# Two quarters of expert weights loaded during the mixer, and a refill table shifted by one place

## The edit

The room for descriptors of software DMAs is set to 256 bytes per partition, and an area `area_e` of 16 KB per partition is added. It takes (8, 0), the first quarters of step 0's halves 8 and 9, and SP issues these two DMAs inside the mixer, behind the raw units 24 and 32. The ring's table no longer has (8, 0): `place_of` puts each later pair of quarters one place earlier in the ring, so that a slot may hold the second quarter of one half and the first of the next; the refills follow the list `filled` with a distance of eight pairs. Each place has a semaphore of its own, and PE waits by quarter up to half 31. Where the quarters end and whole slots begin again, halves 32 to 37 wait for the first quarter of the pair six numbers back.

```
+    BESIDE = (STEP_UNITS - 4, STEP_UNITS - 3)
+        area_e = sb("area_e", [P, TT, D])
...
+            if m < SLOTS:
+                at = 2 * (m // 2) + r
+            elif m in BESIDE:
+                at = SLOTS
+            else:
+                at = SLOTS + 1 + 2 * ((m - STEP_UNITS) // 2) + r
+            return 2 * (at // 2 % (SLOTS // 2)) + m % 2, at % 2
...
+            ahead |= {UNITS * (N_IN - 4 + 2 * i): (m, 0) for i, m in enumerate(BESIDE)}
...
-            for both, held in refills:
-                for r in range(2):
-                    unit_used(held // STEP_UNITS, held % STEP_UNITS, r)
-                    for m in both:
-                        load_quarter(m, r)
+            filled = [(m, r) for m in range(0, SPLIT_FILLS, 2) if m not in HELD for r in range(2) if (m, r) != (BESIDE[0], 0)]
+            for i, (m, r) in enumerate(filled[SLOTS:]):
+                held, part = filled[i]
+                unit_used(held // STEP_UNITS, held % STEP_UNITS, part)
+                for n in (m, m + 1):
+                    load_quarter(n, r)
...
             for m in range(SPLIT_FILLS, LAST):
-                unit_used((m - SLOTS) // STEP_UNITS, (m - SLOTS) % STEP_UNITS)
+                if m < SPLIT_FILLS + SLOTS - 2:
+                    ahead_of = m // 2 * 2 - SLOTS + 2
+                    unit_used(ahead_of // STEP_UNITS, ahead_of % STEP_UNITS, 0)
+                else:
+                    unit_used((m - SLOTS) // STEP_UNITS, (m - SLOTS) % STEP_UNITS)
                 load_expert_unit(m, m % STEP_UNITS, m // STEP_UNITS)
...
+                if m < SPLIT_FILLS and pair[0] not in HELD:
+                    for n in pair:
+                        if n in BESIDE and m % 2 == 0:
+                            pe.wait_ge(beside_loaded[BESIDE.index(n)], 16)
+                        else:
+                            slot, part = place_of(n, m % 2)
+                            pe.wait_ge(loaded[slot][part], arrivals(n, m % 2))
...
+    nc = _bacc.Bacc("TRN2", target_bir_lowering=False, num_devices=1, dynamic_dma_scratch_size=256)
```

More of the change, by code:

```diff
@@ L237, in hybrid_layer @@
         in_low_pool = sem("in_low_pool_ready")
-        loaded = [sem(f"expert_half_loaded{i}") for i in range(SLOTS)]
+        loaded = [[sem(f"expert_{part}_loaded{i}") for part in ("half", "second_quarter")] for i in range(SLOTS)]
+        beside_loaded = [sem(f"beside_quarter_loaded{i}") for i in range(2)]
         second_rows = [sem(f"late_second_quarters_loaded{i}") for i in range(3)]
@@ L292, in hybrid_layer, with place_of, arrivals @@
         PRODUCTS_DONE = (STEP_UNITS - 1) * (PAIRS - 2) + 4 * UNITS + FT - 1
-        def arrivals(m):
-            return 16 * sum(2 if i < SPLIT_FILLS else 1
-                            for i in range(m + 1) if i not in HELD and slot_of(i) == slot_of(m))
+        def place_of(m, r):
+            assert m not in HELD and (m, r) not in [(n, 0) for n in BESIDE]
+            if m < SLOTS:
[5 more added lines that the diff above has]
+            return 2 * (at // 2 % (SLOTS // 2)) + m % 2, at % 2
+        split_places = [place_of(m, r) for m in range(SPLIT_FILLS) if m not in HELD
+                        for r in range(2) if (m, r) not in [(n, 0) for n in BESIDE]]
+        split_keys = [(m, r) for m in range(SPLIT_FILLS) if m not in HELD
+                      for r in range(2) if (m, r) not in [(n, 0) for n in BESIDE]]
+        def arrivals(m, r=0):
+            slot, part = place_of(m, r) if m < SPLIT_FILLS else (slot_of(m), 0)
+            last = split_keys.index((m, r)) if m < SPLIT_FILLS else len(split_keys) - 1
+            whole = sum(slot_of(i) == slot for i in range(SPLIT_FILLS, m + 1))
+            return 16 * (split_places[:last + 1].count((slot, part)) + whole)
         SPREAD_BANK = 6
@@ L306, in quarter_of @@
                 return (flat_d[:, 0:D], area_c[:].rearrange("p k s -> p (k s)")[:, KT * P:KT * P + D])[r]
-            return slots[slot_of(m)][:, r * D:(r + 1) * D]
+            if m in BESIDE and r == 0:
+                return area_e[:, BESIDE.index(m), :]
+            slot, part = place_of(m, r) if m < SPLIT_FILLS else (slot_of(m), r)
+            return slots[slot][:, part * D:(part + 1) * D]
         def chunk_psum(n):
@@ L377, in load_quarter @@
             def load_quarter(m, r):
-                sp.dma_start(quarter_of(m, r), half_matrix(m % STEP_UNITS, m // STEP_UNITS)[:, r * D:(r + 1) * D]).then_inc(
-                    held_loaded[HELD.index(m)] if m in HELD else loaded[slot_of(m)], 16)
+                if m in HELD:
+                    signal = held_loaded[HELD.index(m)]
+                elif m in BESIDE and r == 0:
+                    signal = beside_loaded[BESIDE.index(m)]
+                else:
+                    slot, part = place_of(m, r)
+                    signal = loaded[slot][part]
+                sp.dma_start(quarter_of(m, r),
+                             half_matrix(m % STEP_UNITS, m // STEP_UNITS)[:, r * D:(r + 1) * D]).then_inc(signal, 16)
             ahead = {UNITS * N_IN + 4 + i: at for i, at in enumerate(((2, 0), (2, 1), (7, 1), (0, 0), (0, 1), (1, 0), (1, 1)))}
+            ahead |= {UNITS * (N_IN - 4 + 2 * i): (m, 0) for i, m in enumerate(BESIDE)}
             for u in range(N_UNITS):
@@ L409, in load_expert_unit @@
             def load_expert_unit(m, j, pair):
-                sp.dma_start(slots[slot_of(m)], half_matrix(j, pair)).then_inc(loaded[slot_of(m)], 16)
+                sp.dma_start(slots[slot_of(m)], half_matrix(j, pair)).then_inc(loaded[slot_of(m)][0], 16)
             def load_again(n, j, pair):
@@ L441, in _ @@
             N_HALVES = PAIRS * STEP_UNITS
-            refills = [((m, m + 1), m - SLOTS) for m in range(SLOTS, HELD[0], 2)]
-            refills += [((m, m + 1), m - HELD[0]) for m in range(STEP_UNITS, SLOTS + STEP_UNITS, 2)]
-            refills += [((m, m + 1), m - SLOTS) for m in range(SLOTS + STEP_UNITS, SPLIT_FILLS, 2)]
-            for both, held in refills:
-                for r in range(2):
-                    unit_used(held // STEP_UNITS, held % STEP_UNITS, r)
-                    for m in both:
-                        load_quarter(m, r)
+            filled = [(m, r) for m in range(0, SPLIT_FILLS, 2) if m not in HELD for r in range(2) if (m, r) != (BESIDE[0], 0)]
[4 more added lines that the diff above has]
+                    load_quarter(n, r)
             sp.wait_ge(logits_ready, 1)
@@ L471, in load_pair @@
                         sp.dma_start(quarter_of(m + i, r), half_matrix(j + i, pair)[:, r * D:(r + 1) * D]).then_inc(
-                            loaded[slot_of(m + i)] if r == 0 else second_rows[(m - LATE) // 2], 16)
+                            loaded[slot_of(m + i)][0] if r == 0 else second_rows[(m - LATE) // 2], 16)
             unit_used(PAIRS - 2, SLOTS - 2)
@@ L820, in arrived @@
                 pair = (m // 2 * 2, m // 2 * 2 + 1)
-                if m % 2 == 0:
+                if m < SPLIT_FILLS and pair[0] not in HELD:
+                    for n in pair:
+                        if n in BESIDE and m % 2 == 0:
+                            pe.wait_ge(beside_loaded[BESIDE.index(n)], 16)
+                        else:
+                            slot, part = place_of(n, m % 2)
+                            pe.wait_ge(loaded[slot][part], arrivals(n, m % 2))
+                elif m % 2 == 0:
                     for n in pair:
@@ L825, in arrived @@
                         else:
-                            pe.wait_ge(loaded[slot_of(n)], arrivals(n))
+                            pe.wait_ge(loaded[slot_of(n)][0], arrivals(n))
                 elif LATE <= m < LATE + 6:
@@ L1959 @@
     from concourse.bass_utils import run_bass_kernel_spmd as _run
-    nc = _bacc.Bacc("TRN2", target_bir_lowering=False, num_devices=1)
+    nc = _bacc.Bacc("TRN2", target_bir_lowering=False, num_devices=1, dynamic_dma_scratch_size=256)
     arrays, args = {}, []
```

## What the kernel has to compute

```
def expert_block(args):
    tok, e = args
    xb = x_pad[tok]
    hb = jax.nn.silu(xb @ w1[e]) * (xb @ w3[e])
    return hb @ w2[e]
...
h = layer_norm(DEEPNORM_ALPHA * h + ffn, ln2_g[l], ln2_b[l])
```

## Baseline

| | before |
|---|---|
| median of 3 runs | 1291.73 us (1290.21 to 1292.29) |
| profiled execution, first to last instruction | 1290.0 us |
| PE busy | 1240.9 us, 96% |
| DVE, ACT busy | 445.6 us, 35%; 321.2 us, 25% |
| moved by DMA | 472.28 MB, mean 366 GB/s |
| moved in 50 to 250 us (mixer) | 180 to 197 GB/s in each 50 us |
| moved in 640 to 1200 us (experts) | 427 to 428 GB/s |

### One profiled run, no edit

How to read it: one execution, slowest core, us unless ns; L and a number is a source line. 1 busy time by engine, 2 the same in 40 slices (tenths; PEclk the granted TensorE clock), 3 DMA queues, 4 the chain that set the end, 5 groups by cost and what they waited for, 6 DMA issues and landing times.

```text
span 1290.0 us, 15356 instructions
## 1 busy us (share of the span) xinstructions
PE 1240.9 (96%) x6679; PEld 715.3 (55%) x6679; DVE 445.6 (35%) x635; ACT 321.2 (25%) x545; POOL 9.8 (1%) x18
## 2 busy tenths in 40 slices
PE   6999999999999999999999998999899999999997
PEld 5989989988754544444444444444443444444433
DVE  7788997755410203132130211102020211111026
ACT  6344343534331121111111111111121111111212
POOL 2000000000000000000000000000000000000000
PEclk9999999999999999999999999999999999999998
DMA  8565555597899999999999999999999999999996
GB/s 289 184 215 175 188 174 191 177 342 265 324 379 423 415 423 429 423 427 428 428 427 426 428 428 427 428 427 428 427 429 427 426 429 428 427 427 428 423 413 241
DMA packets 71000, 472.28 MB, mean 366 GB/s; under 512 B 7963, under 2 KB 8547, under 8 KB 41235
## 3 DMA queue, kind: packets, MB, share of 16 engines
q1 hardware_dynamic: 70498, 470.48, 89.9%
q10 hardware_dynamic: 432, 0.79, 0.2%
HBM read 469.14 MB, written 2.10 MB: 365 GB/s over the span
## 4 chain that ended last, share of the span: by engine, by line
PE 76%; DMA 21%; DVE 2%; SPq 0%; issue 0%; ACT 0%; DVEq 0%
PE psum L891 30%; DMA ring<-in_w_dram 19%; PE psum L647 9%; PE psum L674 9%; PE psum L813 7%; PE psum L936 6%; PE psum L610 5%; PE psum L613 2%; DMA area_g<-in_w_dram 2%; PE psum L849 2%; PE psum L850 2%; PE psum L971 1%; PE psum L878 1%; DMA area_a<-in_x_dram 1%; PE psum L790 1%; DVE area_d L1414 0%
## 5 line engine op out<-in xcount | busy, mean ns | idle before, releaser
L891 PE MATMUL psum<-ring,area_c 128*64 128x512 f32 x1504 | 338.9, 604 | 19.9 <-DMA ring<-in_w_dram 19.9
L891 PEld LDWEIGHTS psum<-ring,area_c 128*64 128x64 f32 x1504 | 109.7, 139 | 229.9 <-issue 228.8
L1256 ACT ACTIVATE area_c<-psum,gain 128x128 f32<-128x128 f32 x256 | 96.2, 456 | 294.9 <-PE psum L813 294.9
L1816 DVE TENSOR_TENSOR area_a<-area_a,psum 128x512 f32<-128x512 f32 x56 | 38.3, 684 | 358.4 <-PE psum L850 358.4
L936 PE MATMUL psum<-ring,area_d 128*64 128x512 f32 x704 | 154.8, 594 | 3.1 <-DMA ring<-in_w_dram 3.1
L1422 DVE TENSOR_TENSOR w_low<-ring,w_high 128x2048 fp32r<-128x2048 f32 x56 | 128.3, 2291 | 67.8 <-ACT w_high L1103 67.5
L1103 ACT ACTIVATE w_high<-ring 128x2048 fp32r<-128x2048 f32 x56 | 107.3, 1917 | 149.3 <-PE psum L647 43.8
L813 PE MATMUL psum<-one_hot,area_b 128*128 128x128 f32 x1024 | 124.9, 278 | 0.8 <-DVE one_hot L1743 0.8
L813 PEld LDWEIGHTS psum<-one_hot,area_b 128*128 128x128 f32 x1024 | 118.0, 192 | 13.1 <-issue 12.2
L1800 DVE TENSOR_TENSOR y_low<-psum,y_high 128x512 fp32r<-128x512 f32 x64 | 42.7, 687 | 235.4 <-ACT y_high L1265 235.4
L891 PE MATMUL psum<-slot,area_c 128*64 128x512 f32 x272 | 120.6, 595 | 1.6 <-DMA area_g<-in_w_dram 1.6
(11 more groups left out here) (224 smaller groups left out, 1075.3 us busy)
## 6 DMA issues: line engine op xcount, KB each, us to landing
ring<-in_w_dram SPq DMA_DIRECT2D x112, 2048.0 KB, 25.7
ring<-in_w_dram SPq DMA_DIRECT2D x52, 1024.0 KB, 9.6
ring<-in_w_in_dram SPq DMA_DIRECT2D x40, 1024.0 KB, 5.1
slot<-in_w_dram SPq DMA_DIRECT2D x19, 2048.0 KB, 24.9
area_g<-in_w_dram SPq DMA_DIRECT2D x19, 2048.0 KB, 29.5
ring<-in_w_out_dram SPq DMA_DIRECT2D x16, 1024.0 KB, 5.2
slot<-in_w_dram SPq DMA_DIRECT2D x10, 1024.0 KB, 9.3
area_g<-in_w_dram SPq DMA_DIRECT2D x10, 1024.0 KB, 11.2
```

The source lines that it names most:

```text
L891: mm = pe.matmul(psum[i * CAP:(i + 1) * CAP, j // UNITS, :], gathered[:, kk, i * CAP:(i + 1) * CAP], w[i][:, k, :], start=kk == 0, stop=kk ...
L1256: ins = act.activation(gathered[:, k, :], psum[:, 2 + g % 2, k % 4 * P:(k % 4 + 1) * P], ACT.Identity, scale=gain[:, 0, k:k + 1], bias=gai ...
L1816: v.tensor_tensor(area_a[:, 0, cols], area_a[:, 0, cols], psum[:, at, :], ALU.add)
```

## A guess before measuring

The experts were taken as bound by the DMA stream: -4.9 + 2.6 + 1.4 + 4.9 + 0.2 = +4.2 us on the median 1291.7 gives 1295.9, say 1296.0, range 1291.4 to 1297.6.

## On the chip

The edit hardly moved the run time (+0.37%).

The changed kernel takes 1296.34 us (median of five runs, 1294.66 to 1298.36) where the kernel before takes 1291.73. The ratio is 1.0037, 95% interval 1.0027 to 1.0048: 3.5 to 6.2 us slower. The forecast was 1296.0, slower.

A forecast was written before the change was run, and what follows sets the result against it.

The forecast's parts named there:

- The bound: Experts: bound by the DMA stream, so the end moves with its bytes or with time it stands idle.
- The mixer: Added quarters behind raw units 24 and 32: cost taken as zero, at most 3.3 us; rival of a waiting mixer 0.08.
- The ring that runs dry: Refills from (18, 1) on: one pair less queued, stream dry 2.6 us at (20, 0) and 1.4 at (22, 0).
- The switch: Quarters to whole slots: halves 32 and 33 wait for (26, 0), stream dry for 4.9 us.
- Halves 34 and 35: At the switch: they wait for (28, 0), and nothing is added; landed by 503.4 us.
- Halves 36 and 37: At the switch: they wait for (30, 0), stream dry for 0.2 us; landed by 513.4 to 513.5 us.
- the latency: Restart of an idle stream: 2.85 us from issue until it fills again, at most 3.4; the 4.2 us sum hangs on it.
- The fixed cost by the page: Skill's fixed DMA cost of about 2.0 us on the software path would make the sum 3.4 instead of 4.2 us.
- The rule on regimes: Skill's rule that interleaving several regimes may improve the time, cited for moving bytes from the experts' stream into the mixer.
- the bytes alone count: Rival: the stream does not run dry and the change gains 4.9 us, 1286.8; chance 0.08.
- Some 24 us of waits: PE's DMA waits on line 891: some 24 instead of 20 us, a sign expected in the profile after.
- A step or two earlier: Experts: PE runs out of loaded weights, and its first DMA waits come, a step or two earlier.

The follow-up runs named there:

- the experiment with the loads alone: Kernel before plus the small room for software DMAs, the added area and two unused 1 MB loads behind raw units 24 and 32: 1291.86 us, ratio 1.0000.
- the kernel with the late waits alone: Kernel before with only the waits of halves 32 to 37 as in the changed kernel: 1295.47 us, ratio 1.0032.
- the ninth place: Changed kernel with `area_e` kept in the ring as a ninth place for pairs of quarters, quarters up to half 55: 1288.28 us, ratio 0.9968.

## Afterwards

### Why the prediction was right

**The bound.** The end moved with the DMA stream. In 640 to 760 us PE already idles 5.3 us (114.66 of 120; before, 0.9), and from 1000 to 1200 us the stream is as full as before. The last DMA in the chain of waits, which PE's last pieces wait for, lands at 1230.13 + 26.04 = 1256.2 us instead of 1249.6: 6.6 us later, 4.8 without the 1.8.

```profile
1230.13 26.04 DMA area_g<-in_w_dram
```

**The mixer** was taken at zero; the experiment with the loads alone gives 1.0000. In the trace of after, raw unit 25, behind the quarter, takes 5.3 us to land where it took 5.0, and raw unit 33 at most 5.2.

**The ring that runs dry** was taken at 2.6 + 1.4 = 4.0 us. At (20, 0) the stream stood for 417.0 + 5.3 - (407.1 + 10.0) = 5.2 us between two landings of quarters 2.45 us long: dry for 2.8, forecast 2.6. The forecast went on to (22, 0) with 1.4; the trace has 420.4 + 7.7 - (417.4 + 7.4) - 2.45 = 0.85, about 0.9 us, at (20, 1), which the forecast passed over, and 428.2 + 5.8 - (420.8 + 9.8) - 2.45 = 0.95 at (22, 0). In all, the last quarters land at 481.4 - 1.8 = 479.6 us instead of 479.8. Of the 4.9 us 0.2 were left, not 0.9: dry for 4.7. The small rest is in later gaps.

**The switch** was taken at 4.9 us for halves 32 and 33. Half 32 landed at 482.8 + 8.0 = 490.8, so the stream started on it at 485.9, 4.5 us behind the last quarter's landing. That the ring was dry for 0.7 us more than forecast and the switch for 0.4 less goes together: the restart hangs on PE's event, so a stream that is done later is idle for less. Halves 34 and 35, which the forecast let through at no cost, landed 491.9 + 9.4 - (483.2 + 12.5) - 4.9 = 0.7 us later than right behind. That is not a hole, for the stream was full meanwhile, and no term of the forecast stands for it (the last section has more of its kind):

```profile
492.00:502.00 10.00, 10.00 (x42) 4.10 (x40) 5.32 (x8) 0.00 (x0) 0.00 (x0) 1.00 1.01 426
```

Halves 36 and 37, taken at 0.2, followed right behind. The sum is -4.9 + 4.7 + 4.5 + 0.7 = +5.0 us, and directly, halves 36 and 37 landed at 503.1 + 12.9 - 1.8 = 514.2 instead of 509.3: +4.9. Forecast was +4.2 with bounds of +3.9 to +4.8, the runs measured 1296.34 - 1291.73 = 4.6 us.

**The term that was too small** is the latency, 2.85 us, on which the text hung the sum. Half 32 found a dry stream, and there it was 8.0 - 4.9 = 3.1 us, in the kernel with the late waits alone 8.3 - 4.9 = 3.4: within the bounds, in their upper half. By 3.1 us half 36 would have landed at 502.7 + 3.1 + 4.9 = 510.7 us, by 3.4 at 511.0; it landed at 502.7 + 8.4 = 511.1, right behind half 35. So the latency that was too small and the late landing at half 34, which the forecast did not know of, lead to nearly the same place, and the trace does not tell them apart. The runs alone, with 3.5 to 6.2 us, do not tell 4.2 from 4.9.

**The fixed cost by the page.** By the 2.0 us that the Trainium skill (DMA: Bandwidth & Descriptors, Anatomy of one DMA) gives for the software path, the sum would have been 3.4 us, an estimate from that page's figure; no run here is of that path. The hardware path shows 2.85 us with a lone quarter and 3.1 and 3.4 with a half on a dry stream.

**The rule on regimes.** The Trainium skill (Perfetto Trace Analysis, Optimization Strategy) has it that interleaving regimes may improve the time. That held only when the ring kept as much queued as before: with eight places it gave nothing or a loss, with nine the kernel was 3.5 us faster. The rival "the bytes alone count" falls for the changed kernel and is what the ninth place makes true.

**PE.** Some 24 us of waits on the ring's DMAs were expected on its costliest line, against 19.9; the wait of after is:

```profile
PE psum L932 <- DMA ring<-in_w_dram: 22.1, 9, 2.7
```

That is half of the rise that was forecast, 2.2 us instead of 4. The rest shows as work: PE's busy time is 1246.1 us instead of 1240.9, with the same 6679 products. Behind six of these nine waits the first piece of 32 products takes 8.6 to 8.8 us instead of 7.1; before the change that is so behind four of nine, so two more such pieces make up some 3.5 of the 5.2 us. One of them in the chain of waits (columns: start and duration, us), behind a wait of 2.2 us, and the granted clock there (0.65, third number from the right, between the two levels of 1.2 and 2.4 GHz that are 0.5 and 1.0):

```profile
1048.77 8.78 PE psum L932 x32
...
1058.09 3.68 PE psum L847 x32
1061.77 7.02 PE psum L932 x32
```
```profile
1048.80:1050.50 1.70, 1.70 (x6) 0.66 (x8) 0.00 (x0) 0.00 (x0) 0.00 (x0) 0.65 1.04 443
```

The step of the forecast that took PE's waits as the measure of the loss was therefore too simple; the landings are the measure. "A step or two earlier" was about right: the first wait comes less than half a step (of some 59 us) earlier, at 724 instead of 747 us, the first one of 2.7 us a whole step, at 754 instead of 806.

**The 1.8 us ahead of the experts** are not the change's. Raw unit 24, which is issued ahead of the first added load, starts at 147.66 us in the trace of after and at 146.09 in that of before, so most of the 1.8 us are there already; in the experiment with the same loads and the same small room it starts at 143.91, in the one with the late waits alone at 145.07. What moves it from trace to trace stays open.

### What to carry to other kernels

When a DMA stream is full, ask how much is queued in it: the time from issue to landing less that of a lone transfer of the same size. In this kernel taking bytes out of a full stream was worth nothing that could be measured where less was queued than the bytes taken out; it paid only when the buffers let the next transfers be issued earlier as well. Room that was used once and then dropped did not do that, room that stayed in the ring did. And the place where the ring changed its unit made some fills wait longer: that cost the 4.6 us where little was queued, and nothing that could be measured where the queue was deep.

### What the runs showed beyond what was expected

Quarters of 1 MB (8 KB in each partition) move 421 GB/s in a full stream and halves of 2 MB 428 to 429; the share of busy time, 1.01, does not show it, and it costs 1.5 us over 24 halves (0.4 to 2.8).

Now and then a half lands 5.3 to 6.4 us behind the one before it instead of 4.9. In the trace of after this is so at half 38, 506.1 + 15.8 - (503.1 + 12.9) = 5.9 us, with the stream full, and at half 34 above, 5.6. Each of the eight traces has two or more between 480 and 1200 us, at different times; that of before has seven, at 544.5, 647.7, 742.0, 850.0, 953.8, 1062.0 and 1166.0 us, so 94 to 108 us apart. They put about 1 us of uncertainty on a comparison of two landings. What they come from stays open.
